# Down biases by a gate matrix, and a new order at the start and the end of a mixer and expert layer

**Profile.** The page is one execution under the profiler, slowest core; times in us unless marked ns, Lnnn a source line. Parts: engine busy times, 40 slices in busy tenths (PEclk is TensorE's granted clock), DMA queues, the critical chain, the costliest instruction groups (busy, mean ns, idle before and its releaser), DMA issues.

```text
span 1627.4 us, 22373 instructions
## 1 busy us (share of the span) xinstructions
PE 1565.8 (96%) x7488; PEld 1252.0 (77%) x7488; DVE 1332.8 (82%) x1150; ACT 1027.7 (63%) x895; POOL 400.0 (25%) x310
## 2 busy tenths in 40 slices
PE   7899999999969999999999999999999999999996
PEld 5677666887858888888888888888888788888883
DVE  4653333546569999999999999999999999999996
ACT  4433434332247777777777777777777777777771
POOL 3000000000004422224432223442222443222330
PEclk9999999999979999999999999999999999999999
DMA  8122011225369999999999999999999999999953
GB/s 304 56 76 78 27 52 52 104 102 201 164 257 386 393 405 392 391 391 368 387 366 387 384 387 380 372 372 380 384 383 383 375 377 375 385 382 385 379 178 130
DMA packets 76400, 477.04 MB, mean 293 GB/s; under 512 B 12744, under 2 KB 14232, under 8 KB 23320
## 3 DMA queue, kind: packets, MB, share of 16 engines
q1 hardware_dynamic: 66136, 451.81, 70.7%
q0 software_dynamic: 10224, 24.68, 6.4%
HBM read 463.78 MB, written 23.67 MB: 300 GB/s over the span
## 4 chain that ended last, share of the span: by engine, by line
PE 89%; DVE 6%; ACT 3%; issue 1%; DMA 1%; SPq 0%; ACTq 0%; POOL 0%; POOLq 0%; DVEq 0%
PE bank L821 15%; PE bank L823 14%; PE bank L825 14%; PE bank L835 7%; PE bank L838 7%; PE bank L836 7%; PE bank L570 5%; PE bank L572 5%; PE bank L571 5%; PE bank L575 4%; PE bank L712 1%; PE bank L688 1%; ACT w_hi L985 1%; PE bank L810 1%; DVE scoreT L1311 1%
## 5 line engine op out<-in xcount | busy, mean ns | idle before, releaser
L1425 DVE TENSOR_TENSOR w_lo<-raw,w_hi 128x2048 fp32r<-128x2048 f32 x384 | 865.7, 2286 | 42.4 <-ACT w_hi L1123 41.1
L1123 ACT ACTIVATE w_hi<-raw 128x2048 fp32r<-128x2048 f32 x384 | 731.6, 1914 | 109.8 <-PE bank L825 103.7
L821 PE MATMUL bank<-w_hi,xe_hi 128*128 128x512 f32 x1024 | 412.5, 403 | 1.8 <-DVE w_lo L1425 1.8
L823 PE MATMUL bank<-w_lo,xe_hi 128*128 128x512 f32 x1024 | 400.3, 391 | 0.0
L825 PE MATMUL bank<-w_hi,xe_lo 128*128 128x512 f32 x1024 | 316.5, 390 | 0.0
L821 PEld LDWEIGHTS bank<-w_hi,xe_hi 128*128 128x128 f32 x1024 | 192.8, 188 | 52.4 <-issue 16.1
L1693 POOL COPY six_now<-row_ix 128x1 int32 (+1 forms) x31 | 64.3, 2075 | 661.1 <-ACT y_sb L1161 661.1
L825 PEld LDWEIGHTS bank<-w_hi,xe_lo 128*128 128x128 f32 x1024 | 192.5, 188 | 41.9
L823 PEld LDWEIGHTS bank<-w_lo,xe_hi 128*128 128x128 f32 x1024 | 193.1, 189 | 36.2
L835 PE MATMUL bank<-w_hi,aT_hi 128*128 128x512 f32 x512 | 199.3, 389 | 1.5 <-DVE aT_lo L1491 1.5
L836 PE MATMUL bank<-w_lo,aT_hi 128*128 128x512 f32 x512 | 199.2, 389 | 0.0
(11 more groups left out here) (225 smaller groups left out, 1825.1 us busy)
## 6 DMA issues: line engine op xcount, KB each, us to landing
raw<-in_wexp SPq DMA_DIRECT2D x384, 1024.0 KB, 8.0
raw<-in_wmix SPq DMA_DIRECT2D x29, 1024.0 KB, 4.8
bias_row<-bias_scratch SPq DMA_DIRECT2D x192, 3.0 KB
xT_in<-in_xT SPq DMA_DIRECT2D x4, 512.0 KB, 7.2
x<-in_x SPq DMA_DIRECT2D x1, 2048.0 KB, 7.7
x_scratch<-x SPq DMA_DIRECT2D x4, 512.0 KB, 5.8
end_x<-acc_scratch SPq DMA_DIRECT2D x4, 512.0 KB, 5.0
out<-ln_t SPq DMA_DIRECT2D x4, 512.0 KB, 2.6
```

Of the source, the lines that this page charges most:

```text
L821: pe.matmul(banks[b][:, :], xe_hi[:, k, :], w_hi[s][:, cols[b]], start=half == 1 and k == 0, stop=False)
L823: pe.matmul(banks[b][:, :], xe_hi[:, k, :], w_lo[s][:, cols[b]], start=False, stop=False)
L1123: A(w_hi[j % 4][:, :], raw[j][:, :], ACT.Copy).then_inc(first.hi, 1)
L1425: TTO(w_lo[j % 4][:, :], raw[j][:, :], w_hi[j % 4][:, :].bitcast(F32), ALU.subtract)\
```

**Timings so far.**

- median of 3 runs: 1630.62 us (1627.91 to 1630.88)
- the profiled execution: its own time, its span: 1629.21 us, 1627.4 us
- busy: TensorE, VectorE, ScalarE, GpSimd: 1565.8, 1332.8, 1027.7, 400.0 us
- 20 to 100 us: TensorE busy: 71.4 of 80 us
- 140 to 180 us: TensorE busy, granted clock: 36.41 of 40 us, 0.91
- 450 to 470 us: TensorE busy, granted clock: 10.78 of 20 us, 0.54
- 560 to 1540 us: TensorE, VectorE, ScalarE busy: 980.00, 947.04, 748.34 of 980 us
- 1600 to 1627 us: TensorE, VectorE busy: 15.79, 17.52 of 27 us

**Task.**

```python
y_fox  = forgetting_attention(...)
y_gla  = head_rms_norm(gated_linear_attention(...), gla_norm_g) * silu(gr)
y_moba = block_sparse_attention(...)
x1 = layer_norm(ALPHA * x + (sum_n sigmoid(gates_n) * (y_n @ w_branch_n)) @ w_out, ln1_g, ln1_b)
top_v, top_i = lax.top_k(x1 @ w_router + b_router, 4);  gates = softmax(top_v)
def expert_block(xb, e):
    h = xb @ w_gu[e] + b_gu[e]
    gate, upv = minimum(h[:, 0::2], 7.0), clip(h[:, 1::2], -7.0, 7.0)
    act = (upv + 1.0) * (gate * sigmoid(1.702 * gate))
    return act @ w_dn[e] + b_dn[e]
f = sum over a token's four experts of gate * expert_block(x1[token], e)
out = layer_norm(ALPHA * x1 + f, ln2_g, ln2_b)
```

**Patch.** The bias of the down product leaves the turns: of six bias products of a turn, four are left. In its place a matrix of each token's gates by expert (`g_sum`, split into high and low parts, transposed into `g_T`) is multiplied at the end with the down biases of all experts (`b_parts`) into the same sums as the last result. In the last turn, half of the products of the last two chunks are taken ahead of the activation's transposes, the w_lo of the last chunk stands behind the activation, and the sums at the end begin with the bias and the identity products. Chunk 1 of the mixer is loaded and split in two halves. TensorE runs 16 products of zeros at the start, and 11 of constants ahead of the first gathered rows. Each level stands one projection step later in `EARLY`; the attention's first fill stands ahead of carry 3, and the following fills move up by one step. GpSimd prepares its scatter before it waits for the result.

```diff
-EARLY = [... ("mt", FK), ("level", 0), ("mt", FK + 1), ("level", 1), ("tok", 0), ("tok", 1), ("level", 2), ...
-         ("tok", 6), ("tok", 7), ("level", 5), ("mt", MQ), ("level", 6), ("mt", MQ + 1), ("level", 7), ("mt", MK), ("mt", MK + 1),
+EARLY = [... ("mt", FK), ("mt", FK + 1), ("level", 0), ("tok", 0), ("tok", 1), ("level", 1), ("tok", 2), ("tok", 3), ("level", 2), ...
+         ("tok", 6), ("tok", 7), ("level", 4), ("mt", MQ), ("level", 5), ("mt", MQ + 1), ("level", 6), ("mt", MK), ("level", 7), ("mt", MK + 1),
...
+                if c == 1:
+                    sp.dma_start(raw[1][:, 0:D], wmix[1][:, 0:D]).then_inc(half_in, 16)
+                    sp.dma_start(raw[1][:, D:CW], wmix[1][:, D:CW]).then_inc(mix_in[1], 16)
...
+            def keep_running(n, lhs, rhs):
+                for _ in range(n):
+                    pe.matmul(bank[0][:, :], lhs, rhs, start=True, stop=True)
+            pe.wait_ge(early_lo, 1)
+            keep_running(16, zeros[:, 0:P], zeros[:, :])
...
             for s in range(FILL_STEPS):
-                if s == 1:
-                    carry(3)
...
                 if s == 1:
-                    columns(*fill(s))
+                    columns(*fill(1))
+                    carry(3)
+                    columns(*fill(2))
                     pe.wait_ge(yT_lo_ready, 2)
...
-                if s != 1:
-                    columns(*fill(s))
+                if s != 1 and s + (s > 0) < FILL_STEPS:
+                    columns(*fill(s + (s > 0)))
...
                         if j == 10:
                             pe.wait_ge(first.tr_lo, e * 4 + 3)
+                            if not start:
+                                pe.wait_ge(first.y_copied, e)
                         split_ready(e, j)
+                        if last_one and j == CPE - 1:
+                            down(j - 10, j % 4, (0,))
+                            pe.wait_ge(first.act_ready, 2 * E)
+                            pe.wait_ge(first.tr_lo, 4 * E - 1)
+                            transposes4(first, bank[6], act[1], 0)
+                            down(j - 10, j % 4, (1,)).then_inc(first.used, 1)
+                            continue
...
-                        if not start:
-                            pe.wait_ge(first.y_copied, e)
                         for b in (2, 3) if last_one else (0, 1, 2, 3):
                             bias(b, start=b < 2)
-                        for b in (4, 5):
-                            bias(b, start=True)
...
+                        down(3, 1, (0,))
+                        pe.wait_ge(g_lo, 1)
+                        for t in range(TT):
+                            last = transpose(bank[7][0:3 * E, t * P:(t + 1) * P], g_parts[:, t, :].bitcast(F32))
+                        last.then_inc(gT_done, 1)
+                        down(3, 1, (1,)).then_inc(first.used, 1)
...
             pe.wait_ge(route_ready, 1)
+            keep_running(11, ident_b, cst_b[:, 0:4 * P])
             pe.wait_ge(first.gathered, 16)
...
+            pe.wait_ge(b_lo, 1)
+            pe.wait_ge(gT_read, 1)
             for t in range(TT):
...
+                    if t or h == 0:
+                        end_matmul(t, h, g_T[:, t * P:(t + 1) * P], b_parts, start=True)
+                    if t == 0 and h == 0:
+                        end_matmul(t, 1, g_T[:, t * P:(t + 1) * P], b_parts, start=True)
+                    if h == 0:
+                        pe.wait_ge(acc_in[t], 16)
+                    end_matmul(t, h, ident, end_x[t])
+                    if t == 0 and h == 0:
+                        pe.wait_ge(token_ready, 1)
+                        pe.wait_ge(first.y_copied, E)
+                    end_matmul(t, h, to_token[:, t, :], y_last, stop=True).then_inc(end_sum, 1)
...
                     chunk = first.split_next(e, j, last_one)
-                    if chunk:
+                    if chunk and not (last_one and j == 9):
                         place_low(*chunk)
                     if j in (3, 9):
                         activate(first, e, j // 6)
                 if last_one:
+                    glink = linked(dve, token_step, 1)
+                    TTO(of_token[:, :, :, :], iota..., ix_f..., ALU.is_equal).then_inc(token_step, 1)
                     dve.wait_ge(first.tr_hi, 4 * E)
                     act_low(first, 1, bank[6])
+                    place_low(E, 5)
+                    dve.wait_ge(token_step, 1)
+                    glink(TTO(g_token[:, :, :, :], of_token[:, :, :, :], gate_w..., ALU.mult))
+                    dve.tensor_reduce(g_sum[:, :, :], g_token..., AX.X, ALU.add).then_inc(g_ready, 1)
+                    dve.wait_ge(g_hi, 1)
+                    TTO(g_parts[:, :, 2 * E:3 * E], g_sum[:, :, :], g_parts[:, :, 0:E].bitcast(F32), ALU.subtract).then_inc(g_lo, 1)
+                    dve.wait_ge(b_hi, 1)
+                    TTO(b_parts[E:2 * E, :], b_in[E:2 * E, :], b_parts[E:2 * E, :].bitcast(F32), ALU.subtract).then_inc(b_lo, 1)
```

More of the change, by code:

```diff
@@ L78, in by_tokens @@
     return TOK_A <= mt < MQ or TOK_B <= mt < GATE
[L82 to L85, removed]
+EARLY = [("mt", SMALL), ("mt", GQ), ("mt", GK), ("decay", 0), ("mt", FQ), ("mt", FQ + 1), ("mt", FK), ("mt", FK + 1),
+         ("level", 0), ("tok", 0), ("tok", 1), ("level", 1), ("tok", 2), ("tok", 3), ("level", 2), ("tok", 4), ("tok", 5),
+         ("level", 3), ("tok", 6), ("tok", 7), ("level", 4), ("mt", MQ), ("level", 5), ("mt", MQ + 1), ("level", 6),
+         ("mt", MK), ("level", 7), ("mt", MK + 1), ("carry", 0), ("tok", 8), ("carry", 1), ("tok", 9),
          ("tok", 10), ("carry", 2)] + [("tok", n) for n in range(11, 16)]
@@ L197, in build_kernel @@
         xe_lo = at("xe_lo", [P, KT, P], F32R, C0 + 22528)
-        bias_row = at("bias_row", [P, 2, 512], BF16, C0 + 26624)
+        bias_row = at("bias_row", [P, 512], BF16, C0 + 26624)
         aT_hi = [at(f"aT_hi{h}", [P, 4, P], F32R, D1 + 4096 * h) for h in range(2)]
@@ L207, in build_kernel @@
         to_token = at("to_token", [P, TT, P], F32, D0 + 16384)
+        b_in = at("b_in", [3 * E, D], F32, A0 + 49152)
+        b_parts = at("b_parts", [3 * E, D], F32R, A0 + 53248)
+        of_token = at("of_token", [P, TT, TOPK, E], F32, A0 + 57344)
+        g_token = at("g_token", [P, TT, TOPK, E], F32, A0 + 59392)
+        g_sum = at("g_sum", [P, TT, E], F32, A0 + 61440)
+        g_parts = at("g_parts", [P, TT, 3 * E], F32R, A0 + 61952)
+        g_T = at("g_T", [3 * E, T], F32R, A0 + 63488)
         cst = small("cst", [P, 3 * P + 17], F32)
@@ L253, in build_kernel @@
         w_r = at("w_r", [P, KT, E], F32, D0 + 16384)
+        zeros = at("zeros", [P, 4 * P], BF16, D0 + 12288)
         onehot_s = at("onehot_s", [P, TT * TOPK, P], F32R, C0)
@@ L290, in build_kernel @@
         gates_ready, gates_out, acc_set = sem("gates_ready"), sem("gates_out"), sem("acc_set")
-        ln2_in, acc_in, out_done = sem("ln2_in"), [sem(f"acc_in{t}") for t in range(TT)], sem("out_done")
-        m_hi, m_lo, x_hi, x_lo = sem("m_hi"), sem("m_lo"), sem("x_hi"), sem("x_lo")
+        end_in, acc_in, out_done = sem("end_in"), [sem(f"acc_in{t}") for t in range(TT)], sem("out_done")
+        m_hi, m_lo, early_hi, early_lo = sem("m_hi"), sem("m_lo"), sem("early_hi"), sem("early_lo")
         used, first_tile, token_tile, proj_read = sem("used"), sem("first_tile"), sem("token_tile"), sem("proj_read")
@@ L315, in build_kernel @@
         extra_in, extra_step, extra_ready = sem("extra_in"), sem("extra_step"), sem("extra_ready")
-        end_step, gather_begun, extra_hot, extra_table = (
-            sem(n) for n in ("end_step", "gather_begun", "extra_hot", "extra_table"))
+        end_step, half_in, gather_begun, extra_hot, extra_table = (
+            sem(n) for n in ("end_step", "half_in", "gather_begun", "extra_hot", "extra_table"))
         experts_done, end_var, end_std, end_ready, token_step, token_ready, end_sum = (
             sem(n) for n in ("experts_done", "end_var", "end_std", "end_ready", "token_step", "token_ready", "end_sum"))
+        b_hi, b_lo, g_ready, g_hi, g_lo, gT_done, gT_read = (sem(n) for n in (
+            "b_hi", "b_lo", "g_ready", "g_hi", "g_lo", "gT_done", "gT_read"))
         class Stream:
@@ L390, in build_kernel, with linked @@
         block = ctx.enter_context(nc.Block())
-        def linked(eng, s):
-            count = [0]
+        def linked(eng, s, begun=0):
+            count = [begun]
             def link(ins):
@@ L452, in bias_rows @@
             def bias_rows(w, e=None, gate_of=None):
-                for b in range(6):
+                for b in range(4):
                     of = gate_of if b < 2 else e
@@ L458, in bias_rows @@
                         continue
-                    g = b % 4
                     src = bias_of[of, :, b * 512:b * 512 + 512] if isinstance(of, int) else \
                         bias_of[bass.ds(of, 1), :, b * 512:b * 512 + 512].rearrange("e q n -> (e q) n")
```

(106 more changed lines are left out.)

**Effect.** About level: a run takes 0.32% less time than it did.

| | before | after |
|---|---|---|
| median of 10 runs each, in turns on one chip | 1629.18 us | 1624.64 us (1621.43 to 1627.33) |
| ratio after to before, 95% interval | | 0.9968 (0.9959 to 0.9976) |
| span of the profiled execution | 1627.4 us | 1623.0 us |
| turn, from the chain: 29 turns | 35.28 us | 35.11 us |
| start to turn 1 | 526.73 us | 524.10 us |

A forecast was written before the change was run, and what follows sets the result against it. The prediction took TensorE to bound the expert loop, and its waits to bound the rest. Terms of 6.5 + 5.5 + 2.5 + 1.5 + 3 + 2 made 21 us, 20 kept: 1610.5 us, between 1603 and 1619.

The forecast's parts named there:

- the loop's term: Expert loop: without the last two of six bias products, 0.2 us less in each of 32 turns, 6.5 us.
- The end: Last turn and closing sums: w_lo of 2.20 us moved behind the activation, identity products begun earlier, 2 us less.
- The attention's fills: Ahead of carry 3: nine projection products cover 2 of 3.6 us waited for y_gla, plus some clock, 2.5 us less.
- The levels: Ahead of the loop: a projection tile before each level covers most waits for scoreT and k_dec, 5.5 us less.
- The prediction's rival: Later level reads stand ahead of w_lo, 2.5 us at each of eight levels, ending near 1636 us; slower: chance 0.02.
- The start: Mixer's second chunk: its low part of 2.30 us gates the second tile; the half ready some 3 us sooner.
- the gather: First gathered rows: idle products ahead raise the granted clock of 0.54 for transposes and first products, 1.5 us less.

**Why the prediction was wrong.**

The forecast was 20 us less, about 1610 us; it became 4.5 us, from 1629.18 to 1624.64. That the kernel gets faster was right, and the loop's term nearly so. The terms outside the loop failed, two of them in sign.

**The main cause of the gain is the two bias products that left each of 32 turns.** With two such products put back the turn is 35.28 us again instead of 35.11, as in the kernel before, and the whole 4.2 us slower, 1628.80 instead of 1624.64 us. The prediction took 0.2 us a turn, 6.5 us in all (0.2 x 32 is 6.4); it is 0.167 us, 5.3 us in all. The row of bias products itself shrank by 0.21 us, from 0.54 to 0.33. The product behind the biases stays at 0.43 us with four as with six. VectorE had the slack to follow.

**The end, forecast at 2 us less, became 3.1 us longer.** The step that failed is that the closing order, with the w_lo moved behind the activation and the identity products begun earlier, delivers the last sums sooner. The chain ahead of them did become shorter: the activation no longer waits for a w_lo of 2.20 us. But between the last product of the experts and the sums TensorE reads a count and branches over the code of extra expert passes. In the changed kernel it stood still there for 2.78 us, and a 16 KB transfer of instructions began 0.15 us before the last product's end and took 1.25 us. The first pairs of sums behind the gap took 1.7 to 1.9 us, where they take 1.0 at full clock. With TensorE's read and branch left out the kernel took 1620.21 us, 4.4 us less, that transfer was missing, the sums began at once and stayed at 1.0 to 1.1 us. From turn 30 to the end it then took 76.3 us, 1.3 us less than before: so much of the 2 us did the shorter chain bring, once the branch was out of its way. The standstill was there in all five profiles of the changed kernel and its variants that keep the branch, 2.40 to 2.97 us; the slow sums were in four of them, and in the fifth, with the levels at their old places, the clock stayed at 1.00. Before, the same branch left at most 1.43 us of standstill, over which the last result was being scaled anyway (its copy ended at 1603.13 and the first sum began at 1603.27 us). The prediction never priced the branch, since no row of before showed it. The Trainium skill, "Runtime: NRT & Kernel Launch", section "Instruction fetch mechanics", says that a taken branch whose target is not among the code at hand "forces a DMA fetch of the target page before execution can continue". The 16 KB transfer in this gap, which is gone without the branch, agrees with it.

Why the branch was hidden before is not settled. In the kernel before a transfer of instructions of the same size began 1.9 us ahead of the last product's end; in the five profiles just named it began between 0.2 us ahead of that end and 0.4 us behind it, and the next product came 2.5 to 2.9 us after its start. A wait for the gate matrix, new among the last products, could have held it up; but with that wait moved behind the branch the gap was still 2.72 us. Where the code lies relative to the blocks it is fetched in may matter; this was not tried, and the kernel before was not run without its branch.

**The attention's fills, forecast at 2.5 us less, cost 3.3 us.** The step that failed is that the nine projection products moved ahead of carry 3, to cover a wait for y_gla, are time won. TensorE did wait 2.6 us less for y_gla. But the fills are a fixed stock laid out over 36 steps, in which each attention unit needs some products to cover ScalarE's and VectorE's part; two in the second step leave the later ones other, sometimes shorter fills, and the last step none. In the profile probs were waited for 5.9 us, mix_acc 3.6 us, where with the old order it is 3.3 and 2.2 us, and behind one wait for yT_lo that had doubled to 1.3 us the granted clock was 0.57 from 187.5 to 191.5 us. With the fills' old order alone put back the kernel took 1621.30 us.

**The levels, forecast at 5.5 us less, brought 2 to 3.5.** The mechanism, a projection tile put ahead of each level to cover its wait, was right: with the old places alone put back the waits for scoreT and k_dec of 7.6 and 1.0 us came back to the digit, the first gathering started 3.5 us later and the kernel took 1626.71 us. The term was over-sized because a part of the gap only changed its owner: of the 8.6 us, 2.5 are still waited for scoreT, and 3.0 are new. The first token tile now comes earlier, stands still for these 3.0 us, and starts at 55.10 us, just behind the end of the w_lo of 2.29 us that VectorE began at 52.71; the next products are slow as after the old gap. The prediction's rival, that VectorE's reading of the levels would stand ahead of a w_lo that TensorE wants, did not come about here: VectorE sat idle for 2.81 us ahead of this w_lo, until ScalarE's w_hi of the chunk was done, which had followed four other copies (f_q, 2.41 us).

**The start, forecast at 3 us less, brought 1.** The step that failed is that the second chunk's low part gated the second tile for all the time by which its half is ready sooner. It stood in the chain of waits before, but TensorE waited for it only this long (total, times, longest):

```profile
PE bank L570 <- DVE w_lo L1254: 0.3, 1, 0.3
```

Until then the first tile kept TensorE busy. The second tile starts at 16.96 instead of 17.95 us, and the rest of the gain is the clock in the first tile: 16 products of zeros ended at 7.6 us, TensorE then stood still for 2.2 us until x was there, and after two products it was at 0.43 us each for seven of them, where it had been ten before. In the profile of the run without the branch, the start being the same code, the first tile's products went at 0.23 us each throughout, behind a standstill of 3.3 us, and the third chunk's high part started at 26.91 us, against 28.53 in the changed kernel and 29.64 before: what the idle products bring differs from one execution to the next. The Trainium skill, "TensorE: Matmul & The Clock Gate", section "What's actually happening", says that "activity releases the throttle". Here the last of the products of zeros went at the higher of the two clocks, and behind the gap the clock stayed up in one execution and fell in another.

**At the gather 1.5 us less were forecast from idle products ahead of the first gathered rows, and 0.7 to 1.0 is what six of seven profiles show.** From the first gathered rows' transposes to those at the end of the first turn it took 28.9 us before and 29.65 us in the changed kernel's profile, where the clock fell again behind the idle products, but 27.9 to 28.2 us in the six experiments that keep these products. The windows of 464 to 468 us, of before, of after and of the run with two products back in each turn, show how much of this is the clock (TensorE's busy time and products, other engines', then the granted clock, third from the end):

```profile
464.00:468.00 4.00, 3.44 (x10) 2.26 (x9) 3.76 (x4) 0.64 (x2) 1.43 (x3) 0.50 0.99 414
```

```profile
464.00:468.00 4.00, 4.00 (x12) 3.10 (x11) 1.93 (x1) 0.00 (x0) 0.00 (x0) 0.55 1.01 420
```

```profile
464.00:468.00 4.00, 4.00 (x19) 3.33 (x18) 2.00 (x1) 0.00 (x0) 0.00 (x0) 1.00 1.00 419
```

With the branch left out and the old fills together the kernel took 1616.99 us, 12.6 us less than the runs of the kernel before beside it (1629.60 us). Of the 21 us that the terms added up to, 8.4 are then missing. By the figures above the terms fell short by 1.2 (loop), 2 (start), 2 to 3.5 (levels), 2.5 (fills), 0.5 to 0.8 (gather) and 0.7 us (end), 8.9 to 10.7 us in all, so the split is right only to about 2 us.

**What to carry to other kernels.**

What leaves the queue of an engine that is busy throughout comes back turn by turn, and is read from the spacing of one mark. What is moved to fill a wait must be taken from somewhere: ask which step loses it, and whether that step has a wait of its own. A piece in the chain of waits should be priced by the time for which an engine really waited for it, 0.3 us at this start where 3 were hoped for. When a closing chain is shortened, look for what ran unseen beside it, such as a branch and its code, since it becomes the end of the chain.

**What the runs showed of the hardware.**

- A read of a count and a branch that skips code left TensorE standing still for 2.40 to 2.97 us behind its last product in five profiles, and with the lower clock behind it cost 4.4 us in the times; with a wait moved from ahead of it to behind it the gap was still 2.72 us.
- Behind gaps of 1.0 to 3.0 us the granted clock fell in some executions and stayed in others: behind the same idle products and the same gaps of 1.0 us it was 0.55 in one and 1.00 in another, in the same 4 us; behind the branch it was 0.59 after a gap of 2.78 us and 1.00 after one of 2.97 us.
- Six three-row products on four row groups took 0.54 us and four took 0.33 us; the product behind them took 0.43 us either way.
